# Prompt attention rows finished four heads at a time, and other step shares for the sample attention's key and value phases

## The edit

The results of four heads are kept side by side in one tile (`o4`); each row block is divided and subtracted with the accumulator read from PSUM, without a copy of it to SBUF first. Squares, sum, mean, power and scaling are done once for four heads, after the fourth. The scratch for the squares moves to another buffer. A value step of the sample attention yields 0.85 instead of 0.6, and the total is set to match.

```diff
--- before.py
+++ after.py
@@ -455,11 +455,10 @@
             su4 = A1[:, 10240:12288].bitcast(F32)
             PT = [W3[:, i * 1024:(i + 1) * 1024].rearrange("p (m q) -> p m q", m=4) for i in range(4)]
             gt_b = [W3[:, 4096 + i * 2048:4096 + (i + 1) * 2048].rearrange("p (r d) -> p r d", r=4) for i in range(2)]
-            epo = [W3[:, 8192 + i * 256:8192 + (i + 1) * 256].bitcast(F32) for i in range(8)]
-            epe = [W3[:, 10240 + i * 16:10240 + (i + 1) * 16].bitcast(F32) for i in range(8)]
-            epa = [W3[:, 10368 + i * 516:10368 + (i + 1) * 516].bitcast(F32) for i in range(2)]
-            ept = W3[:, 11400:11656].bitcast(F32)
-            epq = W3[:, 11656:11912].bitcast(F32)
+            o4 = [W3[:, 8192 + i * 1024:8192 + (i + 1) * 1024].bitcast(F32).rearrange("p (h c) -> p h c", h=4) for i in range(4)]
+            epe = [W3[:, 12288 + i * 32:12288 + (i + 1) * 32].bitcast(F32) for i in range(4)]
+            ept = W3[:, 12416:12672].bitcast(F32)
+            epq = gtmp
             aoT = [W3[:, 10240 + i * 512:10240 + (i + 1) * 512].rearrange("p (h t) -> p h t", h=4) for i in range(2)]
             x1b = [W3[:, i * 2048:(i + 1) * 2048].bitcast(F32) for i in range(2)]
             xnf = [W3[:, 4096 + i * 2048:4096 + (i + 1) * 2048].bitcast(F32) for i in range(3)]
@@ -883,28 +882,26 @@
                     P.tt('dve', pv, pv,
                          EB[:, idx, h:h + 1, :].to_broadcast([128, 2, 128]), ALU.mult)
 
-            epi = [0]
-
             def epilogue(c, h, qb):
-                k = epi[0]
-                epi[0] += 1
-                av = epa[k % 2]
-                P.copy('dve', av[:, 0:258], pb[4 + qb][:, 0:258])
-                acc = av[:, 0:258].rearrange("p (m x) -> p m x", m=2)
-                o_, e_ = epo[k % 8], epe[k % 8]
+                acc = pb[4 + qb][:, 0:258].rearrange("p (m x) -> p m x", m=2)
+                k = (c % 2) * 2 + qb
+                o_, e_ = o4[k], epe[k]
                 P.recip(e_[:, 0:2], acc[:, :, 128])
                 P.tt('dve', e_[:, 2:3], e_[:, 1:2], neglam, ALU.mult)
                 P.ts('dve', ept, acc[:, 0, 0:128], e_[:, 0:1], None, op0=ALU.mult)
-                P.stt('dve', o_, acc[:, 1, 0:128], e_[:, 2:3], ept, ALU.mult, ALU.add)
-                P.tt('dve', epq, o_, o_, ALU.mult)
-                P.red('dve', e_[:, 3:4], epq, ALU.add)
-                P.ts('dve', e_[:, 4:5], e_[:, 3:4], 1.0 / 128, EPS, op0=ALU.mult, op1=ALU.add)
-                P.tt('pool', e_[:, 5:6], e_[:, 4:5], cst[:, 0:1], ALU.pow)
+                P.stt('dve', o_[:, h, :], acc[:, 1, 0:128], e_[:, 2:3], ept, ALU.mult, ALU.add)
+                if h < 3:
+                    return None
+                P.tt('dve', epq.rearrange("p (h c) -> p h c", h=4), o_, o_, ALU.mult)
+                P.red('dve', e_[:, 4:8], epq.rearrange("p (h c) -> p h c", h=4), ALU.add)
+                P.ts('dve', e_[:, 8:12], e_[:, 4:8], 1.0 / 128, EPS, op0=ALU.mult, op1=ALU.add)
+                P.tt('pool', e_[:, 12:16], e_[:, 8:12], cst[:, 0:1].to_broadcast([128, 4]), ALU.pow)
                 t = c * 2 + qb
-                return (QT[:, h, t * 128:(t + 1) * 128], o_, e_[:, 5:6])
+                return (QT[:, :, t * 128:(t + 1) * 128], o_, e_[:, 12:16])
 
             def scale_out(item):
-                P.ts('dve', item[0], item[1], item[2], None, op0=ALU.mult)
+                out, o_, r = item
+                P.tt('dve', out, o_, r.rearrange("p (h a) -> p h a", a=1).to_broadcast([128, 4, 128]), ALU.mult)
 
             late = []
 
@@ -921,7 +918,9 @@
                                  VS[:, pblk, h, 0:129], start=(u == 0 and pos == 0 and m == 0),
                                  stop=(u == 2 * c + qb and pos == 1 and m == 1))
                 if u >= 2 * c:
-                    late.append((j + 4, epilogue(c, h, r)))
+                    item = epilogue(c, h, r)
+                    if item:
+                        late.append((j + 4, item))
                 while late and late[0][0] <= j:
                     scale_out(late.pop(0)[1])
 
@@ -1053,7 +1052,7 @@
                             P.mm(bK[0:64, 0:1], pv, onesb[:, 0:1], start=(tt_ == 0), stop=False)
                         if t % 4 == 2:
                             gn += 1
-                        yield 0.6
+                        yield 0.85
                     P.mm(bS[0:64, :], Pn[0:8, :], SVs[s_], start=False, stop=True)
                     P.mm(bK[0:64, 0:1], Pn[0:8, :], onesb[0:8, 0:1], start=False, stop=True)
                     P.recip(sm2[0:64, 2:3], bK[0:64, 0:1])
@@ -1090,7 +1089,7 @@
                 elif t == 16:
                     P.dma('sp', xbf[0][0:32, :], xs)
 
-            STEPS_TOTAL = 4 * (33 + 1.2 + 19.2 + 1.6)
+            STEPS_TOTAL = 4 * (33 + 1.2 + 27.2 + 1.6)
             uw = [1.0 if u < 2 * c + 1 else 0.6 for (c, h, u, sp) in units]
             usum, done = 0.0, 0.0
             for j in range(len(units) + 2):
```

## The program it belongs to

```python
def diff_attn(q, k, v, q_pos, k_pos, lam, rel_bias):
    s = jnp.einsum('bqhmd,bkhmd->bhmqk', q, k,
                   preferred_element_type=jnp.float32) * (DA_DK ** -0.5)
    ...
    p = jax.nn.softmax(s, axis=-1)
    a = p[:, :, 0] - lam * p[:, :, 1]
    return jnp.einsum('bhqk,bkhd->bqhd', a.astype(v.dtype), v)
...
    o = attend(q, k, v, lam)
    o = rmsnorm(o, p['g_subln']) * (1.0 - lam_init)
```

## The kernel as it stood

| what | value |
|---|---|
| time, median of 3 runs | 2102.24 us (2090.54 to 2111.93) |
| the profiled execution's own time | 2100.8 us |
| its span, slowest core | 2099.2 us (the eight cores: 2042.3 to 2099.2) |
| mean granted TensorE clock of the cores | 0.785 to 0.797 |
| PE busy | 1298.3 us, 62% |
| DVE busy | 1000.7 us, 48% |
| ACT busy | 720.9 us, 34% |
| POOL busy | 388.9 us, 19% |
| attention stage in the span, with the samples' steps | about 610 to 1340 us |

### Its profile

The page is one execution under the profiler, slowest core; times in us unless marked ns, Lnnn a source line. Parts: engine busy times, 40 slices in busy tenths (PEclk is TensorE's granted clock), DMA queues, the critical chain, the costliest instruction groups (busy, mean ns, idle before and its releaser), DMA issues.

```text
span 2099.2 us, 31571 instructions; the slowest of 8 cores (2042.3 to 2099.2 us)
## 1 busy us (share of the span) xinstructions
PE 1298.3 (62%) x10432; PEld 740.9 (35%) x10432; DVE 1000.7 (48%) x2139; ACT 720.9 (34%) x1017; POOL 388.9 (19%) x422
## 2 busy tenths in 40 slices
PE   2466546666658777777775767586526787888200
PEld 0233323333336446446433543232213343444100
DVE  1234343444446556656645677675351222322476
ACT  1222221223137557546543653143201222222232
POOL 1000000000012322223232233000011222222231
PEclk9777777777779889878877776698758999999655
DMA  9926677666648888787789656269726957666785
GB/s 155 187 71 111 124 129 101 120 119 101 89 140 241 245 229 237 227 249 211 215 225 235 201 185 206 70 165 186 153 90 222 319 192 213 224 225 222 231 288 170
DMA packets 85267, 384.27 MB, mean 183 GB/s; under 512 B 15986, under 2 KB 28991, under 8 KB 64372
## 3 DMA queue, kind: packets, MB, share of 16 engines
q0 software_dynamic: 51744, 287.61, 56.5%
q1 hardware_dynamic: 33364, 94.65, 13.6%
HBM read 494.89 MB, written 105.42 MB: 286 GB/s over the span
## 4 chain that ended last, share of the span: by engine, by line
PE 33%; DMA 25%; DVE 20%; issue 12%; ACT 7%; SPq 1%; DVEq 1%; POOL 0%; ACTq 0%; POOLq 0%
PE pb L131 29%; DMA s_A<-wbscr,s_A 6%; PE pb L135 4%; DMA s_A<-w_ada 4%; DMA s_A<-cache_v,s_xn 4%; DVE s_W L163 3%; DVE s_W L174 3%; DVE s_A L163 3%; DMA x1scr<-s_W 3%; ACT s_A L146 2%; ACT s_W L146 2%; DMA s_A<-cache_k,s_xn 2%; DVE s_A L169 2%; DMA s_W<-h2scr,s_A 2%; ACT s_sq L146 1%
## 5 line engine op out<-in xcount | busy, mean ns | idle before, releaser
L131 PE MATMUL pb<-s_A,s_W 128*128 128x129 bf16 (+2 forms) x4024 | 681.5, 322 | 168.8 <-DVE s_W L163 46.9
L131 PEld LDWEIGHTS pb<-s_A,s_W 128*128 128x128 bf16 (+1 forms) x4024 | 336.8, 107 | 500.4 <-issue 331.1
L146 ACT ACTIVATE s_W<-pb,s_cst 128x1024 bf16<-128x1024 f32 (+1 forms) x288 | 303.6, 1067 | 212.0 <-PE pb L131 191.5
L146 ACT ACTIVATE s_A<-pb 128x512 f32<-128x512 f32 (+3 forms) x195 | 141.1, 732 | 306.6 <-PE pb L131 245.8
L146 ACT ACTIVATE s_W<-pb 128x512 bf16<-128x512 bf16 (+2 forms) x178 | 106.2, 597 | 386.1 <-PE pb L131 270.2
L135 PE MATMUL pb<-s_idb,s_W 128*128 128x128 bf16 x1668 | 142.4, 237 | 153.7 <-ACT s_A L146 70.9
L131 PE MATMUL pb<-s_W,s_A 128*128 128x256 bf16 (+2 forms) x1088 | 192.6, 315 | 35.8 <-DVE s_W L174 30.7
L174 DVE CAST s_W<-s_A 128x2048 bf16<-128x2048 f32 x128 | 156.7, 1225 | 84.1 <-PE pb L131 35.2
L131 PE MATMUL pb<-s_A 64*128 64x256 bf16 (+3 forms) x1314 | 169.3, 313 | 19.1 <-DVE s_A L160 18.0
L135 PEld LDWEIGHTS pb<-s_idb,s_W 128*128 128x128 bf16 x1668 | 116.0, 107 | 179.4 <-issue 166.7
L163 DVE TENSOR_TENSOR s_W<-s_W,pb 128x512 bf16<-128x512 f32 x48 | 33.0, 688 | 230.8 <-PE pb L135 148.7
(11 more groups left out here) (168 smaller groups left out, 1388.4 us busy)
## 6 DMA issues: line engine op xcount, KB each, us to landing
wbscr<-w_exp POOLq DMA_DIRECT2D x64, 768.0 KB
yscr<-s_W SPq DMA_DIRECT2D x48, 512.0 KB, 5.2
s_xt<-xp SPq DMA_DIRECT2D x32, 512.0 KB, 4.0
s_A<-w_ada POOLq DMA_DIRECT2D x12, 1024.0 KB
s_A<-xp SPq DMA_DIRECT2D x16, 512.0 KB, 5.0
x1scr<-s_W SPq DMA_DIRECT2D x16, 512.0 KB, 5.1
s_A<-x1scr SPq DMA_DIRECT2D x16, 512.0 KB, 8.2
yp<-s_A SPq DMA_DIRECT2D x16, 512.0 KB, 3.0
```

The lines of the kernel that those rows point to most:

```text
L131: return self._add('pe', 'c', lambda e: e.matmul(out, lhsT, rhs, start=start, stop=stop, **kw), [lhsT, rhs], [out])
L146: return self._add('act', 'c', lambda e: e.activation(out, in_, func, bias=bias, scale=scale, **kw), rd, [out, accum_out])
```

## On the chip

The kernel now needs 2.4% less time.

The kernel after takes 2054.09 us (median of 10 runs, 2041.10 to 2075.26) against 2103.47 us before (median of 10, 2090.54 to 2118.90). The ratio is 0.976, 95% interval 0.9725 to 0.9794: about 50 us faster. Some executions are longer because one die shows a lower granted clock (the longest of after, 2075.26 us, at about 0.75); the ratio, and the means over eight cores further down, leave out those that this lengthened by more than 1%.

A forecast was written before the change was run, and what follows sets the result against it. TensorE and ScalarE were taken to bound key phases, gather waits to slow value phases, VectorE to limit only the last 33 us. Shares 12 us, the end about 8, elsewhere perhaps 5: 25 us off, giving 2078 us, range 2052 to 2108.

The forecast's parts named there:

- The shares: Attention stage: each key phase loses about 6 us, value phases waiting for gathers grow perhaps 3; 12 us net over four samples.
- The VectorE time removed: Epilogue: 27 us of copies and some 25 us of squares, reductions and scalings go; some 10 us come back.
- the give-back for reading PSUM: Epilogue arithmetic on VectorE: some 10 us of the saving come back because it now reads PSUM.
- How much of it is on the path: Attention stage: VectorE limits only the last 33 us; about 8 us gained there and perhaps 5 elsewhere.
- the last 33 us: Last short query blocks: VectorE is the limit, busy 24.8 us against TensorE's 12.1; about 8 us gained.
- perhaps 5 us elsewhere: Rest of the attention stretch: perhaps 5 us gained, as key copies and casts stand behind a shorter chain.
- The way to no gain: Denser key phases delay key gathers; head starts wait 0.8 us, 64 times; ends at 2125 us. Over 1% slower: chance 0.08.

## Afterwards

### Why the prediction had the right sign and half the size

The main cause of the measured gain is the shorter epilogue, through VectorE's time: with it alone, at the old shares, the kernel took 2060.3 us against 2105.4 and the attention stage 683.6 us against 730.6, 47 of the 55.6 us that the stage lost in all. Forecast were 2078 us, faster, with a range of 2052 to 2108; measured were 2054.1. The sum gave 25 us where 49 came, and that the time still fell into the range, by 2 us, owes to the width of the range and not to the sum.

- **The shares, forecast 12 us.** The argument was that key phases, where TensorE and ScalarE set the pace, would lose about 6 us each, and that value phases, which wait for gathers, would take the work for about 3 us. With the shares alone the four key phases lost 27.5 us together, 6.9 each, the first three value phases grew 2.4 each, and the stage lost 14.9 us (8.6 us when added to the new epilogue); the kernel took 2094.5 us against 2105.4. The sizes held. That the work went into waits for gathers is borne out less: TensorE's idle time in the stage fell by only 3.2 us (7.5 with the new epilogue), and the rest was a shorter busy time at a higher granted clock, which the argument didn't have.
- **The VectorE time removed, forecast 27 + 25 - 10 us.** The copies were 27.1 us; squares, reductions, means and scalings went from 64 x (292 + 286 + 154 + 281 ns) = 65 us to 16 x (692 + 686 + 170 + 683 ns) = 36, 29 us less. The means taken over the stage put the give-back for reading PSUM at 2 us, not 10: tensor_scalar went from 315 to 345 ns, scalar_tensor_tensor from 352 to 350, the reciprocal from 167 to 165. (Undisturbed, tensor_scalar took 280 ns from SBUF, so reading PSUM itself costs it 65 ns, 4 us for 64 rows; in before it was longer next to gather issues, as the last section shows.) The Trainium skill's page "VectorE: DVE Perf Modes" (Rules for kernel authors) says of work on a matmul's output to accept the slower rate of PSUM or to copy to SBUF first when there are many operations; here the trace shows that two large reads and a small one were not many, 26 ns dearer in sum per row against a copy of 423 ns. The same page's rule for an fp32 tensor_tensor (The TRN2 errata), a fixed part of 151 cycles and one cycle per element at 0.96 GHz, gives an estimate of 291 ns for 128 elements and 691 for 512, and the trace agrees with 292 and 692; that fixed part is what three of every four operations no longer pay.
- **How much of it is on the path, forecast 13 us: this step failed.** It said that VectorE "is not the limit in most of the stretch", since TensorE was busier in the averages, and counted 8 us in the last 33 us and "perhaps 5 us elsewhere". The end was about right: from the last row of the last block pair but one to the last row of all, 32.5 us became 23.9, though the four-head finish behind the last row then gave back some 2 us. Elsewhere the new epilogue alone took another 41 us out of the seven pairs before it (for example 87.6 to 76.7 and 124.5 to 118.2 us). Putting the 64 copies back into the kernel after, 27 us of VectorE, lengthened its stage by 17.8 us and the mean span of its cores by 12.9; going back to one finish per head, 29 us of VectorE, by 26.0 and 19.2. In the stage VectorE was busy 63% of the time and TensorE 71%, and yet 195 of TensorE's 216 us of waits on the slowest core ended with a VectorE operation. TensorE's value products wait for the bias product, the sample's transposes for VectorE's casts and copies, the next head's accumulator for the epilogue itself, and all stand in one queue in which a row took 2.76 us and then 1.06 (plus 0.57 for its share of the four-head finish).
- **The clock, put at nothing.** The forecast has no term for the granted clock. With the new epilogue alone the mean clock of the stage rose from 0.786 to 0.820, and of the 47.0 us by which the stage got shorter 25.0 were less idle time of TensorE and 22.0 less busy time for the same matmuls. Next to the shares alone, the kernel after shows 29.3 us less idle and 11.4 less busy time. So a part of the gain, in TensorE's own busy time 11 to 22 us, came by way of the higher clock. It isn't the whole: with the copies put back TensorE was busy as long as in after (498.2 and 498.6 us), and the stage was still 17.8 us longer. The clock went up in each kernel whose VectorE queue was shorter, but what raised it was not tested.
- **Busy time understated what was removed.** Dependent operations start 0.1 us after the one before ends, so by the estimate from single rows the queue got 72 us shorter (177 to 105) where VectorE's busy time fell by 51. The forecast worked with durations alone.
- **The way to no gain, late key gathers and a longer hold of the accumulator.** Both parts exist and are small. The key gathers' share of the chain of waits rose from 4.2% to 12.1%, but value gathers fell from 10.4% to 6.4%. With the accumulator read straight from PSUM and the rest per head, the wait that ends the accumulator's hold grew from 29.7 to 43.7 us, not by 64 x 0.8 = 51, and the kernel's stage was still 14.7 us shorter than with the copy.
- **Not through the gathers.** Leaving out all but three gathers, the kernel before took 2055.8 us and the kernel after 2010.9; the stages were still 40.2 us apart, where they had been 55.6. So neither a cast that delays a gather nor the 48 power operations fewer ahead of gathers on GpSimd explains the main part of the gain.

What stays open: how the 47 us divide among the three kinds of waits for VectorE, as no run took one of them away by itself; and how much of them is the higher clock's doing, since the clock was never held while the epilogue changed.

### What to carry to other kernels

When several engines pass small pieces of work round in a loop, an engine's busy share doesn't say whether its time is on the path: look at what ended the busiest engine's waits, and price a removal from a serial chain by its occupancy, gaps between dependent operations included. Here, where nearly all of TensorE's waits ended with VectorE, some 72 us less of VectorE's queue brought 47 us of stage, part of it through a higher granted clock. So compare the clock inside the stage that changed, and not only over the kernel. Merge small vector operations across heads before looking for cleverer ones, and don't copy an accumulator out of PSUM for two large reads and a small one. Level the demand for transfers between phases by moving the divisible work, as the shares did, and expect little from it alone, here 9 to 15 us.

### What the runs showed of the hardware

- In VectorE's timeline an operation that needs the result of the one before starts about 0.10 us after its end (1253.67 + 0.16, then 1253.93), and one that doesn't starts about 0.08 us ahead of its end (1253.93 + 0.16, then 1254.01). In before the two medians, over 512 pairs each on eight cores, are 0.10 us behind and 0.08 us ahead. A dependence between neighbours thus cost 0.18 us, more than the 0.16 us of a small operation itself.
- Reading a 128x128 fp32 operand from PSUM instead of SBUF cost scalar_tensor_tensor nothing (350 and 352 ns) and tensor_scalar 65 ns (345 and 280 ns, the latter without gathers).
- The SBUF tensor_scalar was slower while GpSimd issued a gather. In before, on eight cores, it took 280 ns in 320 cases without a gather issue at the same time, and 374 ns on average, up to 501, in the 192 cases with one. From PSUM it took 344 ns next to a gather issue and 345 without.
- The granted clock of TensorE in the attention stage was higher in every kernel with a shorter epilogue: 0.786 before, 0.801 with the shares alone, 0.808 to 0.822 with the epilogue shortened in part or in whole, and 0.807 against 0.836 without gathers. TensorE's busy time multiplied by it stayed between 406 and 411 us in all eight kernels.
- Some 125 MB less of gathers shortened the stage by only 53 us of 731 before and 38 of 675 after (the kernel by 49 and 43), though the chains of waits named gathers for 14.6% and 18.5% of it, some 107 and 128 us: a transfer on the chain was worth a third to a half of its share there.
